# Transposing x before its norm is known, with the roots applied at the evictions of the projections

## The diff under test

- x is transposed as it is, behind eight products of the identity with itself. Its gain is applied at the eviction, the root isn't. Three of the four banks are emptied by VectorE, one by ScalarE.
- After the first eight products of the projection TensorE multiplies ones by DIAG, which spreads the roots of all 256 tokens over all partitions (ROOTS). Channel-major results are multiplied by ROOTS when they are evicted, now by VectorE (kcvc is scaled in its bank, then copied by ScalarE); token-major results take the root as the scale of ScalarE's eviction.
- The sigmoids of the five groups and of z are Exp, Ln(1 + e), Exp on ScalarE; VectorE's addition and reciprocal go.
- Group 3 is emptied ahead of level 0 and convolved ahead of level 1 instead of behind it; its sigmoid on ScalarE comes ahead of kcvc.
- The first unit of `w_in` comes in four transfers, one for each block of 128 channels.

Left out below: hunks that only give a semaphore another name or count.

```diff
@@ -71,13 +71,13 @@
-    g = [(f"norm0_{b}", "DA"[b % 2]) for b in range(4)]
+    g = [(f"norm0_{b}", "DDDA"[b]) for b in range(4)] + [("root_rows", "A")]
     scores = lambda t, i: [(f"s{t}{i}{b}", "D") for b in range(2 + 2 * i)]
     turns = lambda t, i: [(f"p{t}{i}{b}", "A") for b in range(2 if t == "c" else 2 + i)]
-    g += [(f"qkv{b}", "A") for b in range(3)] + [("bq0", "A"), ("bq1", "A"), ("kw0", "A")]
+    g += [(f"qkv{b}", "D") for b in range(3)] + [("bq0", "A"), ("bq1", "A"), ("kw0", "A")]
     g += [(f"tq{i}{b}", "A") for i in range(NT) for b in range(2)]
-    g += [("gc", "D")] + [(f"r{b}", "A") for b in range(3)] + [("qkv4", "A"), ("kw1", "A")] + [(f"qk{b}", "A") for b in range(3)]
-    g += [("kv0", "A")] + [(f"kk{b}", "D") for b in range(6)] + [("qkv3", "A")]
+    g += [("gc", "D")] + [(f"r{b}", "A") for b in range(3)] + [("qkv4", "D"), ("kw1", "A")] + [(f"qk{b}", "A") for b in range(3)]
+    g += [("kv0", "A")] + [(f"kk{b}", "D") for b in range(6)] + [("qkv3", "D")]
...
@@ -139,6 +139,7 @@
         DIAG = sb("DIAG", [P, 2, P])
+        ROOTS = DIAG[:, :, :].rearrange("p a b -> p (a b)")
         PBC = sb("PBC", [P, 12 + 36])
...
@@ -516,7 +517,13 @@
             in_at = 0
+            for j in range(4):
+                sp.dma_start(slots[0][:, j * D:(j + 1) * D], a["w_in"][in_at:in_at + P * D].rearrange("(p n) -> p n", p=P))\
+                    .then_inc(sems[f"in0_column{j}" if j < 3 else "loaded0"], 16)
+                in_at += P * D
             for u, (c0, w) in enumerate(IN_UNITS):
+                if u == 0:
+                    continue
                 load(f"in{u}", a["w_in"][in_at:in_at + P * KC * w].rearrange("(p n) -> p n", p=P))
...
@@ -816,16 +823,15 @@
                     act.wait_ge(sems[f"x_loaded{i}"], 16)
-                    step(act.activation(HT[:, 4 * i:4 * i + 4, :].rearrange("p (h c) t -> p h (c t)", h=2),
+                    step(act.activation(CV[:, 4 * i:4 * i + 4, :].rearrange("p (h c) t -> p h (c t)", h=2),
                                         XR[:, i, :].rearrange("p (h d) -> p h d", h=2), ACT.Square, accum_out=SS[:, i:i + 1]))
+                    if i == 1:
+                        bank_ = wait_filled(act, "norm0_3")
+                        act.wait_ge(sems["cols_loaded"], 16)
+                        for c in (6, 7):
+                            ins = act.activation(HT[:, c, :], bank_[:, (c % 2) * T:(c % 2 + 1) * T], ACT.Copy, scale=COL[:, R_MIX + c:R_MIX + c + 1])
+                        ins.then_inc(sems["emptied_by_act"], 1)
                     rsqrt(RSTD[:, i:i + 1], SS[:, i:i + 1], 1.0 / D, LNV[:, i:i + 1], sems["rstd_ready"])
-                for b in (1, 3):
-                    bank_ = wait_filled(act, f"norm0_{b}")
-                    if b == 1:
-                        act.wait_ge(sems["cols_loaded"], 16)
-                    for c in (2 * b, 2 * b + 1):
-                        ins = act.activation(HT[:, c, :], bank_[:, (c % 2) * T:(c % 2 + 1) * T], ACT.Copy, scale=COL[:, R_MIX + c:R_MIX + c + 1])
-                    ins.then_inc(sems["emptied_by_act"], 1)
...
@@ -854,11 +860,11 @@
-            def empty(name, *pairs):
+            def empty(name, *pairs, scale=1.0):
...
                 for k, (dst, src) in enumerate(pairs):
-                    ins = act.activation(dst, src(b), ACT.Copy)
+                    ins = act.activation(dst, src(b), ACT.Copy, scale=scale)
                 ins.then_inc(sems["emptied_by_act"], 1)
...
@@ -871,18 +877,15 @@
                 act.wait_ge(sems["conv_ready"], CONV_ORDER.index(b) + 1)
-                act.activation(EX[:, 2 * b:2 * b + n, :], CV[:, 2 * b:2 * b + n, :], ACT.Exp, scale=-1.0)\
-                    .then_inc(sems["conv_exp"], 1)
-
-            def take_channels(b):
-                n = 2 if b < 4 else 1
-                empty(f"qkv{b}", (QKVT[:, 2 * b:2 * b + n, 3:3 + T], lambda s: s[:, 0:n * T].rearrange("p (j t) -> p j t", t=T)))
-
-            take_channels(0)
-            take_channels(1)
+                ex = EX[:, 2 * b:2 * b + n, :]
+                step(act.activation(ex, CV[:, 2 * b:2 * b + n, :], ACT.Exp, scale=-1.0))
+                step(act.activation(ex, ex, ACT.Ln, bias=EPSC[:, 1:2]))
+                act.activation(ex, ex, ACT.Exp, scale=-1.0).then_inc(sems["conv_exp"], 1)
+
+            root = lambda i: RSTD[:, i:i + 1]
+            empty("root_rows", (ROOTS, lambda s: s[:, 0:T]))
             silu_exp(0)
             silu_exp(1)
-            take_channels(2)
             silu_exp(2)
...
@@ -891,7 +894,7 @@
                       (NQK[:, i, 0:6, :].rearrange("p (j g) d -> p g j d", g=2),
-                       lambda s: s[:, 12:12 + GW].rearrange("p (g j d) -> p g j d", g=2, d=HD)))
+                       lambda s: s[:, 12:12 + GW].rearrange("p (g j d) -> p g j d", g=2, d=HD)), scale=root(i))
...
@@ -923,12 +926,11 @@
                 ins.then_inc(sems["emptied_by_act"], 1)
-            act.wait_ge(sems["qk_sumsq"], 1)
+            act.wait_ge(sems["qk_ready"], 1)
             rsqrt(RN, N2, 1.0, RNL, sems["qk_rnorm"])
...
                 act.activation(DEC[:, 6 * i:6 * i + 6, :], DEC[:, 6 * i:6 * i + 6, :], ACT.Exp, scale=-1.0).then_inc(sems["decay_exp"], 1)
-            take_channels(4)
             silu_exp(4)
...
@@ -939,16 +941,16 @@
             act.activation(KDE, KDE, ACT.Exp).then_inc(sems["egc_ready"], 1)
-            take_channels(3)
+            silu_exp(3)
             parts = []
...
                                       lambda s, kv=kv, h=h, l=l: s[h * HD:(h + 1) * HD, kv * T + l:(kv + 1) * T]))
+            act.wait_ge(sems["kcvc_scaled"], 1)
             empty("kcvc", *parts)
             take_selected(1)
-            silu_exp(3)
...
@@ -981,9 +983,15 @@
             def take_z(i):
-                empty(f"z{i}", (SIG[:, i, 0:GW], lambda s: s[:, 0:GW]))
+                empty(f"z{i}", (SIG[:, i, 0:GW], lambda s: s[:, 0:GW]), scale=root(i))
+
+            def sigmoid_z(i):
+
+                z = SG[:, i, 0:GW]
                 wait_emptied(act, f"z{i}")
-                act.activation(SG[:, i, 0:GW], SIG[:, i, 0:GW], ACT.Exp, scale=-1.0).then_inc(sems["sig_exp"], 1)
+                step(act.activation(z, SIG[:, i, 0:GW], ACT.Exp, scale=-1.0))
+                step(act.activation(z, z, ACT.Ln, bias=EPSC[:, 1:2]))
+                act.activation(z, z, ACT.Exp, scale=-1.0).then_inc(sems["sig_exp"], 1)
...
@@ -993,14 +1001,14 @@
                         empty(f"tv{i}", (TOK[:, i, 12:18, :], lambda s: heads(s, 3)))
-                    act.wait_ge(sems["nqk_sumsq"], 1)
+                    act.wait_ge(sems["nqk_ready"], 1)
                     rsqrt(MR, M2, 1.0 / HD, N2[:, 0:20], sems["nqk_rnorm"])
                 if lv == 4:
-                    empty("u0", (UTOK[:, 0, :], lambda s: s[:, 0:T]))
+                    empty("u0", (UTOK[:, 0, :], lambda s: s[:, 0:T]), scale=root(0))
                 if lv == 5:
...
                                    lambda s: s[:, 0:4 * NHB].rearrange("p (c k n) -> p k c n", k=2, c=2)))
-                    empty("u1", (UTOK[:, 1, :], lambda s: s[:, 0:T]))
+                    empty("u1", (UTOK[:, 1, :], lambda s: s[:, 0:T]), scale=root(1))
                 if lv == NLV:
...
@@ -1014,12 +1022,14 @@
                                              lambda s: s[0:HD, 0:GW].rearrange("p (a b) -> p a b", b=HD)))
+            sigmoid_z(0)
             nsa_exps(0, "w")
-            act.wait_ge(sems["kc_sumsq"], 1)
+            act.wait_ge(sems["kc_ready"], 1)
             rsqrt(KN2[0:30, 1:2], KN2[0:30, 0:1], 1.0 / HD, LNV[0:30, 0:1], sems["kc_rnorm"])
...
             take_z(1)
+            sigmoid_z(1)
             nsa_exps(1, "w")
...
@@ -1223,19 +1233,29 @@
                     ins = pe.transpose(b[:, (c % 4) * P:(c % 4 + 1) * P], src[:, i, c * P:(c + 1) * P], IDENT[:, :])
                 ins.then_inc(filled, 1)
-            def norm_transposes():
+            def first_transposes():
+                pe.wait_ge(sems["const_ready"], 1)
+                for k in range(8):
+                    pe.matmul(bank("norm0_3")[:, 0:P], IDENT[:, :], IDENT[:, :], start=True, stop=True)
                 for i in range(NT):
-                    pe.wait_ge(sems["xn_ready"], i + 1)
+                    pe.wait_ge(sems[f"x_loaded{i}"], 16)
                     for b4 in range(4):
                         if i == 0:
                             pe_open(pe, f"norm0_{b4}")
                         for c in (2 * b4, 2 * b4 + 1):
                             o = (c % 2) * T + i * P
-                            ins = pe.matmul(bank(f"norm0_{b4}")[:, o:o + P], XR[:, i, c * P:(c + 1) * P], DIAG[:, i, :], start=True, stop=True)
+                            ins = pe.transpose(bank(f"norm0_{b4}")[:, o:o + P], XR[:, i, c * P:(c + 1) * P], IDENT[:, :])
                         if i == NT - 1:
                             ins.then_inc(filled, 1)
-            norm_transposes()
+            def root_rows():
+
+                pe.wait_ge(sems["const_ready"], 2)
```

(95 more changed lines are left out.)

## What the kernel has to compute

```python
def rms_norm(x, g):
    xf = x.astype(jnp.float32)
    return (xf * lax.rsqrt(jnp.mean(xf * xf, axis=-1, keepdims=True) + EPS) * g).astype(x.dtype)

def gdn_mixer(qkv, z, b, a, conv_w, a_log, dt_bias, norm_g):
    qkv = jax.nn.silu(causal_conv(qkv, conv_w))
    q, k, v = jnp.split(qkv, 3, axis=-1)
    ...
    q, k, v = l2norm(heads(q)), l2norm(heads(k)), heads(v)
    beta = jax.nn.sigmoid(b.astype(jnp.float32))
    g = -jnp.exp(a_log.astype(jnp.float32)) * jax.nn.softplus(a.astype(jnp.float32) + dt_bias)
    o = gated_delta_rule(q, k, v, beta, g)
    o = rms_norm(o, norm_g) * jax.nn.silu(heads(z).astype(jnp.float32))
    return o.reshape(B, T, GDN_WIDTH).astype(qkv.dtype)

def first_block(x, ...):
    for l in range(DEPTH):
        h = rms_norm(x, norm_mix[l])
        proj = h @ w_in[l]
        qkv_a, z_a, b_a, a_a, q_b, kv_b, gate_b, u_c = split_columns(proj)
        y_a = gdn_mixer(qkv_a, z_a, b_a, a_a, conv_w[l], a_log[l], dt_bias[l], gdn_norm[l])
        y_b = nsa_mixer(q_b, kv_b, gate_b, nsa_q_norm[l], nsa_k_norm[l], cmp_pos[l], cmp_w1[l], cmp_w2[l])
        y_c = pool_mixer(u_c, pool_w[l], pool_scale[l])
        y = jnp.concatenate([y_a.astype(x.dtype), y_b.astype(x.dtype), y_c.astype(x.dtype)], axis=-1)
        x = x + y @ w_out[l]
        h = rms_norm(x, norm_ffn[l])
        x = x + jnp.square(jax.nn.relu(h @ w_ffn1[l])) @ w_ffn2[l]
    return x

# reference(...) = second_block(first_block(x)): modulated norm, stick-breaking attention,
# modulated norm, a mixture of 32 experts (top 2 of one group of 8), final norm
```

## Where the time went without the edit

| | before |
|---|---|
| median of 3 runs | 1025.2 us (1024.95 to 1025.54) |
| time of the profiled execution | 1027.41 us, its span 1025.7 us |
| TensorE busy | 970.9 us (95%) |
| VectorE busy | 435.5 us (42%) |
| ScalarE busy | 180.8 us (18%) |
| chain that ended last | TensorE 72%, DMA 17%, DMA issue 5%, VectorE 2%, ScalarE 1% |
| DMA | 302.49 MB, mean 295 GB/s; about 427 GB/s in nearly every slice over the last 45% of the span |
| mean granted TensorE clock | 0.984 of full speed |

### Its profile

How to read it: one execution, slowest core, us unless ns; L and a number is a source line. 1 busy time by engine, 2 the same in 40 slices (tenths; PEclk the granted TensorE clock), 3 DMA queues, 4 the chain that set the end, 5 groups by cost and what they waited for, 6 DMA issues and landing times.

```text
span 1025.7 us, 15493 instructions
## 1 busy us (share of the span) xinstructions
PE 970.9 (95%) x6427; PEld 541.7 (53%) x6427; DVE 435.5 (42%) x811; ACT 180.8 (18%) x416; POOL 29.3 (3%) x92
## 2 busy tenths in 40 slices
PE   7999999999999999999999999999888998889996
PEld 6788866576666665568764533333222332223332
DVE  2868577174555566402223663722222122222213
ACT  2233433110000000204342101110001011001111
POOL 8100000000000000000000000000000000000000
PEclk9999998999999999999999999999999999999999
DMA  8424022584766689562243799999999999999994
GB/s 353 177 94 161 3 83 83 203 356 188 285 284 282 282 347 423 210 233 75 90 165 134 307 409 427 427 427 426 427 427 427 427 427 425 428 429 427 416 413 192
DMA packets 30097, 302.49 MB, mean 295 GB/s; under 512 B 5968, under 2 KB 6096, under 8 KB 11472
## 3 DMA queue, kind: packets, MB, share of 16 engines
q1 hardware_dynamic: 30032, 301.53, 71.8%
HBM read 300.47 MB, written 1.05 MB: 294 GB/s over the span
## 4 chain that ended last, share of the span: by engine, by line
PE 72%; DMA 17%; SPq 5%; DVE 2%; ACT 1%; issue 1%; POOL 0%; DVEq 0%; POOLq 0%
PE PS L1639 11%; PE PS L1250 10%; PE PS L1985 9%; PE PS L1245 9%; PE PS L1688 8%; DMA slot<-in_moe_w_up_dram 8%; PE PS L2004 6%; SPq L673 5%; DMA AR<-in_moe_w_up_dram 4%; DMA XH<-in_moe_w_up_dram 4%; PE PS L1961 3%; PE PS L1470 2%; PE PS L1586 2%; DMA slot<-in_moe_w_down_dram 2%; PE PS L1936 1%; PE PS L1682 1%
## 5 line engine op out<-in xcount | busy, mean ns | idle before, releaser
L1639 PE MATMUL PS<-XH,slot 128*128 128x256 f32 x512 | 113.3, 379 | 1.7 <-DVE XH L2513 0.9
L1639 PEld LDWEIGHTS PS<-XH,slot 128*128 128x128 f32 x512 | 97.1, 190 | 21.3 <-issue 8.9
L1245 PE MATMUL PS<-XH,slot 128*128 128x256 f32 x432 | 97.6, 383 | 0.0
L1245 PEld LDWEIGHTS PS<-XH,slot 128*128 128x128 f32 x432 | 80.7, 190 | 12.4 <-issue 1.2
L2004 PE MATMUL PS<-slot,ATT 128*32 128x512 f32 x576 | 67.0, 619 | 9.6 <-DMA slot<-in_moe_w_up_dram 9.6
L1985 PE MATMUL PS<-slot,ATT 128*32 128x512 f32 x544 | 65.3, 607 | 8.8 <-DMA slot<-in_moe_w_gate_dram 4.9
L1250 PE MATMUL PS<-slot,XH 128*128 128x256 f32 (+4 forms) x224 | 71.7, 476 | 0.0
L1985 PE MATMUL PS<-slot,MASKS 128*32 128x512 f32 x576 | 64.3, 594 | 1.8 <-DMA slot<-in_moe_w_down_dram 1.3
L2562 DVE SCALAR_TENSOR_TENSOR AR<-AR 128x384 f32<-128x384 f32 (+1 forms) x112 | 59.9, 612 | 0.0
L1961 PE MATMUL PS<-AR,DIAG 128*128 128x512 f32 x120 | 57.6, 605 | 0.0
L1250 PEld LDWEIGHTS PS<-slot,XH 128*128 128x128 f32 x224 | 42.0, 190 | 26.1 <-issue 14.8
(11 more groups left out here) (469 smaller groups left out, 1188.8 us busy)
## 6 DMA issues: line engine op xcount, KB each, us to landing
slot<-in_moe_w_up_dram SPq DMA_DIRECT2D x18, 2048.0 KB, 30.7
slot<-in_w_ffn_dram SPq DMA_DIRECT2D x16, 2048.0 KB, 8.3
slot<-in_moe_w_gate_dram SPq DMA_DIRECT2D x16, 2048.0 KB, 36.9
slot<-in_moe_w_down_dram SPq DMA_DIRECT2D x16, 2048.0 KB, 36.8
AR<-in_ada_w_dram SPq DMA_DIRECT2D x16, 1536.0 KB, 14.2
AR<-in_moe_w_gate_dram SPq DMA_DIRECT2D x9, 2048.0 KB, 34.1
AR<-in_moe_w_down_dram SPq DMA_DIRECT2D x8, 2048.0 KB, 36.2
AR<-in_moe_w_up_dram SPq DMA_DIRECT2D x8, 2048.0 KB, 34.5
```

The lines of the kernel that those rows point to most:

```text
L1245: ins = pe.matmul(dst, w[:, c * width + col:c * width + col + n], HT[:, c, :], start=(c == 0), stop=(c == KC - 1))
L1639: ins = pe.matmul(PS[:, b, (f % 2) * T:(f % 2 + 1) * T], slots[s][:, c * 512 + f * P:c * 512 + (f + 1) * P], HT[:, c, :], start=(c == 0), ...
```

## On the chip

The edit hardly moved the run time (-0.29%).

The kernel after takes 1021.91 us (median of 20 runs, 1020.37 to 1025.79) where the kernel before takes 1025.47 us: ratio 0.9971, 95% interval 0.9961 to 0.998. By the ratio that is about 3.0 us less (1025.47 x 0.0029), between 2.1 and 4.0 us; the two medians lie 3.6 us apart. One of the 20 executions of the kernel before took 2033.87 us and is left out of the ratio. The profiled execution took 1021.17 us, its span is 1019.4 us.

A forecast was written before the change was run, and what follows sets the result against it. The prediction took TensorE to be the bound where the change acts: 4.0 us gained at the start, nothing for the reciprocals and the 0.33 us wait in level two sum to -4.3 us, giving 1020.9 us, range 1018.4 to 1023.6.

The forecast's parts named there:

- TensorE is the bound, so an earlier start shifts all that follows: From 13.27 us the chain of waits stays on TensorE, so an earlier first projection shifts everything, the expert stage included.
- The start is worth 4.0 us; first product at about 8.7 us, the row product done at 12.7 us: Kernel start: without the root wait and half the passes, the row product ends at 12.7 instead of 16.7 us.
- The reciprocals taken from VectorE are hidden, count nothing: Sigmoids: VectorE still idled 0.92 us after the first z's 2.55 us reciprocal, so removing reciprocals was counted as no gain.
- The wait of 0.33 us in level two goes: TensorE's wait at 98.20 us should vanish, since convolution and sigmoid no longer stand ahead of level two's evictions.
- A sum of -4.3 us: Whole kernel: 4.0 us from the start plus the 0.33 us wait in level two, nothing for the reciprocals.

## Review

### Why the prediction was right, and which of its steps were not

The forecast was 1020.9 us, and the kernel after took 1021.91 us. The main cause of the outcome is the earlier start of the first projection. Before, TensorE waited for the roots until 6.69 us, then spent 6.58 us on sixteen transposing products, and had done the first eight projection products at 16.7 us. After, x is transposed without the roots by 6.9 us, the first block of weights lands at 8.4 us, and the eight products and the added row product are done at 12.63 us. This 4.1 us is seen unchanged at the transposes of the convolved channels (48.33 to 44.23 us), and 4.03 us of it at the first product with the output weights (151.19 to 147.16 us). With the wait on the roots put back, 2.6 us of the 4.1 us were lost at the channels' transposes, part of them to slower products behind the wait, and the whole time isn't told from that of the kernel before (ratio 0.9995, interval 0.9983 to 1.0007).

Step by step:

- **TensorE is the bound, so an earlier start shifts all that follows.** Right. From 12.63 us to 93.76 us the chain of waits stays on it, and behind the output projection both kernels take 829 us to the end, the expert stage with its stream of weights included.
- **The start is worth 4.0 us; first product at about 8.7 us, the row product done at 12.7 us.** The size was right (8.48 and 12.63 us), the reason only in part, so that the agreement is partly luck. The forecast let the transposes end at 8 us and put the evictions of their banks last. The transposes ended at 6.9 us, and the first product waited 1.57 us for its weights. So what counted was that the first unit comes in four blocks, which the forecast didn't price. With TensorE waiting for the whole unit instead, and all else as in the change, it started at 12.21 us and the kernel took 1027.09 us against 1025.13 us of the kernel before, ratio 1.0019 (1.0009 to 1.0028). At the channels' transposes 5.4 us were lost, 3.7 us by the later start and 1.7 us because the products behind the 4.9 us of waiting took 5.38 us instead of 3.72 us (granted clock 0.61 from 12 to 14 us). So the transposes without the roots gain nothing if TensorE can't start on the first block. The last of the four blocks lands at about 12 us; before the change the first product started at 13.27 us without a wait for its weights.
- **The reciprocals taken from VectorE are hidden, count nothing.** This missed for the first three groups. The forecast read the idle time behind the reciprocal of z, at 143 us, and took it for all. Before the change VectorE finished the third SiLU just as TensorE arrived at its transposes, as these rows of the kernel before show (start us, us, engine; PEld is the load of a product's weights):

```profile
47.49 0.69 DVE L2261 TENSOR_TENSOR AR<-AR 128x512 f32<-128x512 f32 x1
...
48.24 1.29 PEld L1275 LDWEIGHTS PS<-IDENT,AR 128*128 128x128 f32 x12 [0.34 <-DVE AR L2261]
48.24 1.53 PE L1275 MATMUL PS<-IDENT,AR 128*128 128x128 f32 x12
```

  It ends at 48.18 us: the products show no idle time and the weight loads a wait of 0.34 us for this very piece, so there was no slack. With the sigmoids back on VectorE and group 3 back behind level one, the chain ran over VectorE from 22.7 to 44.7 us and TensorE lost 1.15 us there. At the first output product it was 0.35 us later than in the kernel after, or 0.66 us if the sooner start of that execution is counted. So the earlier start needs the move to ScalarE to get through whole; what the move would gain without it wasn't run.
- **The wait of 0.33 us in level two goes.** It did not: 0.30 us stayed in one execution, 0.09 us in the other. The forecast took convolution and sigmoid for what stood ahead of ScalarE's eviction. But ScalarE was idle for 0.44 us just before that eviction, waiting for TensorE, in both kernels (at 97.90 us before, at 93.52 us after): the two engines wait for each other in turn, and the new order doesn't touch that. Nor did the order bring it about: with the sigmoids back on VectorE and group 3 back behind level one it was 0.03 us. A similar amount came back elsewhere, since the transposes of the channels and the small products behind them took 1.88 us instead of 2.16 us (48.33 to 50.49, and 44.23 to 46.11 us). Before the change both waited for VectorE: the weight loads of the transposes 0.34 us, and the small products started at 49.66 us, as VectorE finished their input at 49.60 us. After it that input was done at 43.08 us.
- **A sum of -4.3 us.** The trace has 4.34 us where TensorE begins its last z projection (138.10 to 133.76 us) and 4.03 us at the first output product; the measured ratio gives 3.0 us (2.1 to 4.0 us), the medians 3.6 us. The rest is mixed up with the clock: after the wait for the first output weights (1.34 us before, 1.65 us after) TensorE's granted clock fell to 0.50 of full speed in every trace of a kernel that kept this wait, for about 3 us in three and for 10 to 14 us in four. That moves all that follows by up to 3.2 us at equal work, and 2.0 us of the 6.3 us between the two traces are this. The mean granted clock on record for each execution hints at how often the long fall comes: it was below 0.985 in 10 of 29 executions of the kernel after, which hold its slowest times, and in 6 of 49 of the kernel before. In the 20 executions of the kernel after the two groups lie 3.1 us apart, so 0.22 more of the slow kind would cost about 0.7 us, by this estimate most of what lies between 4.0 and 3.0 us. That the change itself makes the long fall more frequent isn't shown. With the wait filled by eight products of no use the clock stayed at 1.00 and the kernel took 1020.38 us (1019.5 to 1021.18), against 1022.63 us (1019.77 to 1024.23) for the kernel after on the same chip.

The Trainium skill, "TensorE: Matmul & The Clock Gate", section "What's actually happening", says that "the default state is throttled, and activity releases the throttle", that there are two levels, and that the moment of change varies between runs. The traces agree: 1.00 and 0.50 of full speed, the falls looked at here within or just behind an idle wait of TensorE, and of unlike length (about 3 and 10 to 14 us) in traces of like work. The section "Part 4: PE-mode transpose" of the same page says that full rate doesn't engage for transposes. Here it does, and the measurement decides: behind eight plain products sixteen transposes took 119 ns each in the kernel after (1.91 us; 1.93 to 2.80 us in four more traces), 228 ns each without the products. In the second case the first projection products then took 4.07 us, near the 3.72 us of the kernel after, so the transposes had raised the rate themselves.

### What to carry to other kernels

When a start is shortened, list everything the first instruction needs with the time at which each is there; the normalized x and the weights came within 1.3 us of each other (13.27 and about 12 us). With TensorE waiting for the whole first unit nothing was left of the gain, and with the wait on the roots put back 1.5 of 4.1 us were left at the channels' transposes and no gain that the whole time could show. An engine that shows no wait before a landmark may still have no slack: compare the end of its last piece with the arrival of the engine it serves (48.18 and 48.24 us) before calling its work hidden. And where an idle wait of 1.5 us on TensorE is followed by a fall of its clock, the wait can cost more than its length: filling it took 2.2 us off the median (1022.63 to 1020.38 us) though the product behind it started no sooner.

### What the runs showed of the hardware

- The wait of 1.20 to 1.65 us for the first output weights was followed by a granted clock of 0.50 in all seven traces that had it, for 3 to 14 us. In the one trace where the wait was filled the clock stayed at 1.00. The length of the wait alone doesn't decide: in the same trace of the kernel after TensorE waited 1.18 us for ScalarE until 165.53 us, and there the clock stayed at 1.00.
- In the first microseconds the column of the granted clock reads 1.00 while products take twice their time (411 ns for a 128-column product before the change; 216 ns is the estimate for full rate, half of the 432 ns that one of 256 columns takes). A transpose took 228 ns there and 109 ns in the middle of the kernel. There the durations decide.
- The four blocks of 512 KB of the first unit, issued from 2.2 us on, landed between 8.1 and 12.2 us, behind 1 MB of x.
- A sigmoid of 128x512 took 1.98 us as three passes on ScalarE (0.63, 0.72, 0.63 us), against 3.77 us for addition and reciprocal on VectorE (0.42 and 3.35 us) beside one pass on ScalarE.
